# Two more tiles of the first adaLN sums moved to TensorE, and expert up weights loaded by halves of 4 MB

**Profiler page.** One profiled execution on the slowest core, in us unless ns is written; L12 is line 12 of the kernel. 1 busy time (PEld: TensorE's weight loads), 2 busy tenths in 40 slices (PEclk: granted clock), 3 DMA queues, 4 the chain that ended last, 5 costly groups with the idle time before them and its releaser, 6 DMA issues.

```text
span 1763.2 us, 25439 instructions
## 1 busy us (share of the span) xinstructions
PE 1700.7 (96%) x10263; PEld 1000.1 (57%) x10264; DVE 957.7 (54%) x1188; ACT 392.2 (22%) x513; POOL 0.8 (0%) x5
## 2 busy tenths in 40 slices
PE   6999999999999999999999999999799999999996
PEld 6888567776777777786444444444344444444442
DVE  3564959867768588556343534343334353434344
ACT  3001034433333233444212212121101010101001
POOL 0000000000000000000000000000000000000000
PEclk8999999999999999999999999999999999999999
DMA  9987539888979788744999999999999999999996
GB/s 397 421 352 308 191 143 344 328 309 342 346 289 361 279 330 339 292 173 183 411 429 428 428 429 429 429 428 428 428 427 429 429 428 429 429 429 429 429 428 287
DMA packets 89701, 642.02 MB, mean 364 GB/s; under 512 B 5939, under 2 KB 6067, under 8 KB 49971
## 3 DMA queue, kind: packets, MB, share of 16 engines
q1 hardware_dynamic: 89218, 639.17, 88.6%
q0 software_dynamic: 144, 1.70, 0.2%
q10 hardware_dynamic: 290, 0.46, 0.1%
HBM read 639.21 MB, written 2.10 MB: 364 GB/s over the span
## 4 chain that ended last, share of the span: by engine, by line
PE 74%; DMA 19%; DVE 3%; issue 2%; DVEq 1%; ACT 0%; SPq 0%
PE ps L1024 18%; DMA ring<-in_exp_w 17%; PE ps L654 8%; PE ps L967 8%; PE ps L749 6%; PE ps L751 6%; PE ps L750 6%; PE ps L711 5%; PE ps L667 3%; PE ps L945 2%; PE ps L994 2%; PE ps L823 2%; PE ps L822 2%; PE ps L824 2%; DMA ring<-in_head_ada_w 1%
## 5 line engine op out<-in xcount | busy, mean ns | idle before, releaser
L1024 PE MATMUL ps<-ring 128*64 128x512 f32 x1968 | 447.1, 596 | 10.2 <-DMA ring<-in_exp_w 9.9
L1024 PEld LDWEIGHTS ps<-ring 128*64 128x64 f32 x1968 | 136.6, 137 | 275.5 <-issue 262.3
L1873 DVE SCALAR_TENSOR_TENSOR r_h<-ps,stat,r_h 128x1024 f32<-128x1024 f32 x124 | 153.6, 1279 | 126.7 <-PE ps L994 126.7
L1832 DVE TENSOR_TENSOR r_c<-ps,scale 128x512 f32<-128x512 f32 x64 | 44.3, 692 | 314.8 <-PE ps L945 305.6
L750 PE MATMUL ps<-g_lo,h_hi 128*128 128x512 f32 x512 | 199.4, 389 | 0.0
L749 PE MATMUL ps<-mix_hi,h_hi 128*128 128x512 f32 x384 | 156.6, 408 | 0.0
L1234 ACT ACTIVATE mix_hi<-ring 128x1024 fp32r<-128x1024 f32 x96 | 101.5, 1061 | 222.3 <-PE ps L751 222.3
L751 PE MATMUL ps<-mix_hi,h_lo 128*128 128x512 f32 x384 | 149.7, 390 | 0.0
L1384 ACT ACTIVATE y_hi<-ring 128x512 fp32r<-128x512 f32 x62 | 38.1, 631 | 468.7 <-DVE ring L1860 468.7
L1583 DVE SCALAR_TENSOR_TENSOR r_m<-ring,col,r_m 128x2048 f32<-128x2048 f32 x53 | 124.4, 2346 | 32.5 <-DMA ring<-in_ada_w 32.4
L654 PE MATMUL ps<-r_h,ring 128*128 128x256 f32 x640 | 140.2, 382 | 0.0
(11 more groups left out here) (285 smaller groups left out, 1736.4 us busy)
## 6 DMA issues: line engine op xcount, KB each, us to landing
ring<-in_exp_w SPq DMA_DIRECT2D x159, 2048.0 KB, 21.3
ring<-in_w_in SPq DMA_DIRECT2D x36, 2048.0 KB, 10.6
r_b<-in_exp_w SPq DMA_DIRECT2D x32, 2048.0 KB, 21.2
ring<-in_ada_w SPq DMA_DIRECT2D x56, 1024.0 KB, 8.0
ring<-in_head_w_in_w SPq DMA_DIRECT2D x20, 1024.0 KB, 14.8
ring<-in_w_o SPq DMA_DIRECT2D x8, 2048.0 KB, 9.4
ring<-in_head_ada_w SPq DMA_DIRECT2D x7, 2048.0 KB, 21.4
ring<-in_branch_w SPq DMA_DIRECT2D x6, 2048.0 KB, 8.4
```

Of the source, the lines that this page charges most:

```text
L1024: last = mm(ps[m * NWIN:(m + 1) * NWIN, 2, :], xe[:, k, :], w[:, o:o + F], start=(k == 0), stop=(k == KT - 1))
L1873: V.scalar_tensor_tensor(out=x1n, in0=ps[:, (6, 4)[t]:(6, 4)[t] + 2, :].rearrange("p b n -> p (b n)"), scalar=tok_w[:, t:t + 1], in1=x1n, ...
```

**Old kernel.**

- median of 3 runs: 1764.9 us (1763.28 to 1766.64)
- the profiled execution: 1765.03 us, of which its span is 1763.2 us
- PE busy: 1700.7 us (96%)
- DVE busy: 957.7 us (54%)
- mean granted TensorE clock: 0.991
- moved by DMA: 642.02 MB, mean 364 GB/s
- chain that ended last: PE 74%, DMA 19%

**Task.**

```
mod = c @ ada_w[l] + ada_b[l]
sh1, sc1, gt1, sh2, sc2, gt2 = jnp.split(mod, 6, axis=-1)
h = modulate(rmsnorm(x, norm1_g[l]), sh1, sc1)
u = h @ w_in[l]
...
x = x + gt1[:, None, :] * (merged @ w_o[l])
h2 = modulate(rmsnorm(x, norm2_g[l]), sh2, sc2)
x = x + gt2[:, None, :] * hier_moe(h2, ...)
```

**Change tried.** Part 0: tiles 2 and 3 go from DVE to PE, ahead of the transposes. PE now waits for all eight copies of the transposed `x` before tile 10, and a product of 512 columns (`warm(1)`) stands behind tile 10 and behind tile 15. Piece 3 of the weights, whose buffer tiles 0 to 3 lie in, waits for four sums of PE and for none of DVE.

Experts: the up weights lie in memory as two halves, each with 32 KB in a row for a partition. Passes 0 to 15 and pass 31 still load quarters (16 KB of such a row for a partition). Passes 16 to 30 load slots 0 and 1, and slots 2 and 3, with one transfer of 4 MB each; each waits until both its slots have been used. PE waits for a half ahead of quarter 0 and quarter 2.

```diff
-BY_PE = (0, 1, 10, 11, 15)
+BY_PE = (0, 1, 2, 3, 10, 11, 15)
...
                 if i >= ADA_FIRST:
-                    sp.wait_ge(acc_step, {3: 2, 4: 6, 5: 8}.get(i, 4 * (i - ADA_FIRST + 1)))
+                    if i > 3:
+                        sp.wait_ge(acc_step, {4: 4, 5: 6}.get(i, 4 * (i - ADA_FIRST + 1)))
                     if i < 7:
-                        sp.wait_ge(pe_summed, (2, 2, 4, 5)[i - 3])
+                        sp.wait_ge(pe_summed, (4, 4, 6, 7)[i - 3])
...
+            def load_half(e, h):
+
+                sp.dma_start(ring[:, 2 * h:2 * h + 2, :].rearrange("p s n -> p (s n)"),
+                             exp_w13[bass.ds(e, 1), h, :, :].rearrange("e p n -> (e p) n")).then_inc(half_in[h], 16)
...
+            def load_by_halves(p, e, prior):
+
+                sp.wait_ge(w13_used, 4 * p + 2)
+                load_half(e, 0)
+                for h in range(2):
+                    sp.wait_ge(w2_used, 4 * p + 2 * h + 2)
+                    load_w2(prior, h)
+                sp.wait_ge(w13_used, 4 * p + 4)
+                load_half(e, 1)
...
-                    load_pass(p, e, prior)
-            with sp.Fori(EARLY, NE) as e:
+                    load_by_halves(p, e, prior)
+            with sp.Fori(EARLY, NE - 1) as e:
                 p = e + more
                 prior = sp.value_load(etab[0:1, bass.ds(p - 1, 1)], min_val=0, max_val=NE - 1)
-                load_pass(p, e, prior)
+                load_by_halves(p, e, prior)
+            end_p = sp.value_load(ntab[0:1, 1:2], min_val=NE - 1, max_val=MAXPASS - 1)
+            load_pass(end_p, NE - 1, NE - 2)
...
-            sum_by_pe(0)
-            sum_by_pe(1)
+            for k in range(4):
+                sum_by_pe(k)
...
+            pe.wait_ge(xT_saved, 8)
             sum_by_pe(10)
+            warm(1)
             sum_by_pe(11)
-            pe.wait_ge(xT_saved, 8)
             sum_by_pe(15)
+            warm(1)
             head_sums(0)
             warm(2)
...
-            def first(p, with_second, buffers):
+            def first(p, with_second, buffers, by_halves=False):
                 for c in range(4):
                     if c % 2 == 0:
                         pe.wait_ge(xe_ready, 2 * p + c // 2 + 1)
-                    if not with_second and c == 0:
+                    if by_halves:
+                        if c % 2 == 0:
+                            pe.wait_ge(half_in[c // 2], 16 * p + 16)
+                    elif not with_second and c == 0:
...
-    given["exp_w13"] = _np.concatenate(up, axis=3)
+    quarters = _np.concatenate(up, axis=3).reshape(NE, 2, 2, P, 2 * 4 * F)
+    given["exp_w13"] = quarters.transpose(0, 1, 3, 2, 4).reshape(NE, 2, P, 2 * 2 * 4 * F)
```

More of the change, by code:

```diff
@@ L312, in build @@
         w13_in = [sem(f"w13_in{c}") for c in range(4)]
+        half_in = [sem(f"half_in{h}") for h in range(2)]
         w2_in = [sem(f"w2_in{i}") for i in range(2)]
@@ L513, in load_w13 @@
             def load_w13(e, c, buffer, landed):
-                sp.dma_start(buffer, exp_w13[bass.ds(e, 1), c, :, :].rearrange("e p n -> (e p) n")
+                o = c % 2 * SLOT
+                sp.dma_start(buffer, exp_w13[bass.ds(e, 1), c // 2, :, o:o + SLOT].rearrange("e p n -> (e p) n")
                              ).then_inc(landed, 16)
+            def load_half(e, h):
+                sp.dma_start(ring[:, 2 * h:2 * h + 2, :].rearrange("p s n -> p (s n)"),
+                             exp_w13[bass.ds(e, 1), h, :, :].rearrange("e p n -> (e p) n")).then_inc(half_in[h], 16)
             for c in (1, 2):
@@ L1045, in first_last @@
                         pe.wait_ge(xe_ready, 2 * p + c // 2 + 1)
-                    pe.wait_ge(w13_in[c], 16 * p + (16 if c else 0))
+                    pe.wait_ge(w13_in[c], 16 * EARLY + (16 if c else 0))
                     for kk in range(4):
@@ L1060, in _ @@
             pe.sem_inc(w13_used, 4)
+            for h in range(2):
+                for _ in range(2):
+                    pe.sem_inc(half_in[h], 8 * EARLY)
             pe.sem_inc(w2_used, 8)
@@ L1093, in _, with whole_pass @@
             first(0, False, early_buffers)
-            def whole_pass(p, buffers):
+            def whole_pass(p, buffers, by_halves=False):
                 pe.wait_ge(xe_ready, 2 * p + 1)
@@ L1100, in whole_pass @@
                 turn_windows(p)
-                first(p, True, buffers)
+                first(p, True, buffers, by_halves)
             with pe.Fori(1, EARLY) as p:
@@ L1111, in _ @@
                 with pe.If(p < more_end):
-                    whole_pass(p, late_buffers)
+                    whole_pass(p, late_buffers, True)
             with pe.Fori(EARLY, NE - 1) as e:
-                whole_pass(e + more, late_buffers)
+                whole_pass(e + more, late_buffers, True)
             pe.wait_ge(xe_ready, 2 * end_p + 1)
```

**After the run.** Slower: a run takes 0.64% more time than it did.

The changed kernel takes **1776.53 us** (median of 5 runs, 1776.16 to 1778.34); the kernel before takes 1764.9 us (median of 5 runs beside them, 1762.79 to 1766.64). The ratio is 1.0064, with a 95% interval of 1.005 to 1.0077. The change costs 11.6 us; the forecast was +5.7 us, 1770.7, in a range of 1765.0 to 1779.0. The profiled execution took 1776.96 us and has a span of 1775.1, 11.9 more than the 1763.2 of before.

A forecast was written before the change was run, and what follows sets the result against it. The prediction took PE's chain to bound the head and expert-weight loading at about 428 GB/s the rest. From 1765.03 us, +1.8 (head) - 1.5 (fewer transfers) + 3.4 (gap) + 2.0 (tail) gave 1770.7 us, range 1765.0 to 1779.0.

The forecast's parts named there:

- the head: Start of kernel: slow sums delay the transposes, then added products keep PE's clock high; +1.8 us, bounds +1.5 and +2.9.
- the gap: Switch from pass 15 to 16: halves wait for two slots during PE's pause, so the load queue empties; +3.4 us.
- the tail: Passes 30 and 31: PE starts quarter 2 one quarter later, partly recovered from waits; +2.0 us, bounds 1.5 and 2.3.
- a small saving: Passes 16 to 30: 30 transfers fewer, at 0.06 us a transfer beside the bytes; -1.5 us, bounds 0 and -1.7.
- Then, at full clock: Head from tile 10 at 31.2 us: all steps run at 2.4 GHz, so `w_in` products start at 42.0 us.
- the clock falls between the tiles: Rival, head: single products don't hold 2.4 GHz; +13.2 us, 1782.1 us, or 1776 if down half the time; chance 0.16.
- The term's upper bound (+2.9): Upper limit in us on the head's predicted cost of +1.8, drawn with the clock kept.
- 5.1 us: Head: time the kept clock would save in `head_sums`, `warm(2)`, tile 15 and the early `w_in` products, at 6.8 us cost.
- 1.74 us a tile: Head: full-clock price of a tile's sum on PE, from tiles 10 and 11 taking 3.47 us together in the profile.
- these covers: Head: piece 3, issued near 24.8 us, and DVE's part 1, 1.5 us early, were predicted to stay hidden behind PE.
- The rival that halves speed nothing: Passes 16 to 30: per-transfer time belongs to packets, so nothing is saved; 1772.2 us; chance counted within the forecast's 0.52.
- no gap: Rival, switch to pass 16: with PE's pause under 8.5 us or faster load issue, 3.4 us go; 1767.3 us; chance 0.12.

The follow-up runs named there:

- e11: Kernel before with only tiles 2 and 3 moved to PE ahead of the transposes, SP's waits matched; no added products or early wait: +4.8 us in the median.
- e6: Kernel before plus only the two single 512-column products and the earlier wait for ACT's copies; tiles 2 and 3 stay on DVE: +6.6 us.
- e7: e1 with two 512-column products behind each of tiles 10, 11 and 15 instead of one behind 10 and 15: less than 1 us from e1.
- e5: e1 without the two single 512-column products, early wait for the copies kept: gained nothing on e1.
- e1: Only the head's part of the change against the kernel before, up weights in quarters everywhere: 1772.32 us, ratio 1.0048.
- e2: Only the half-sized expert loads against the kernel before, head unchanged: 1770.12 us, ratio 1.0021.
- e4: Kernel before with the loop over seven possible extra passes left out on all engines: 1764.71 us, ratio 0.9999.
- e3: e2 with the loop over seven possible extra passes left out on all engines: 1764.42 us, ratio 0.999.
- e12: e2 with the extra-pass loop kept and one condition put ahead of it on every engine: 1765.21 us, ratio 0.9994.
- e8: Kernel before with DVE's mean_square first and single or double full-width products between all the head's steps: 1766.49 us, ratio 1.001.

**Why the prediction was right or wrong.**

**The sign and the parts.** Slower was forecast with 0.68, by the head, the gap and the tail against a small saving, and every one of the four is there. That 1776.5 us lies in the range is owed to the room that the range left for the rivals: the terms' own bounds ended at 1773.8, and the head broke them. In the spans the total was put 6.2 us too low (+5.7 against +11.9): 6.1 of it in the head, of which about 1.4 are the profiled execution's own (at pass 15 the four kernels with its head are 0.6 to 2.1 us later), and +1.0 at the gap, -0.6 in the saving, -0.3 in the tail.

**The head: the step that failed.** The sum had "Then, at full clock" for three tiles, two products, `head_sums` and `warm(2)` from 31.2 us on. Up to there it was right: the four tiles ran at the slow pace, the transposes start at 25.00 us (24.74 forecast) and tile 10 at 31.01 (31.2), and the tiles alone cost 4.1 us in e11 (3.9 forecast). Then the clock held for tile 10 and the product, and fell in tile 11. From 31.01 to 48.27 are 17.3 us, where full clock had 10.8. This is the rival "the clock falls between the tiles", with the clock down for most of the way: 1776 us "for half of it", and it came to 1776.5 with a worse gap. The rival had 0.16; its reason, that the clock had fallen during one-column products after the transposes, was in the trace, and the reason against it, that wide products are close by, was worth nothing: in e6 the clock fell at the first single product, and e7's pairs cost what they brought. The Trainium skill says in "TensorE: Matmul & The Clock Gate", Part 1, that the default state is throttled and that activity releases the throttle. Here the 64 instructions of one-column products ran for 13.79 us without a break at the slow pace, and the pace doubled only during the transposes.

The term's upper bound (+2.9) was no bound, since it was drawn with the clock kept; it should have held the half-speed price. And of the "5.1 us" that the products were to buy nothing came: e5, without them, takes the same time as e1.

A second error lies in what the sum stood on. The head of the profiled execution was 2.2 us faster than four others with the same code, and its "1.74 us a tile" for tiles 10 and 11 was a part of that: in e2 the two take about 4.7 us. The whole span was within 0.2 us of the median all the same, so that could not be seen from one execution: e4, without the loop, is 2.1 us later at pass 15 and only 1.2 us longer in all.

**Piece 3 and DVE.** Piece 3 was issued at 25.03 us, forecast 24.8, and part 1 of DVE never stands in the chain: these covers held. Its first load of 512 KB took 4.2 us on the empty queue and landed at 29.2, where 28.4 was forecast with the same latency that was too small at the gap.

**Fewer transfers: right, and too low.** Forecast 29.26 us a pass and -1.5; measured 29.22 and -2.1 (e3 against e4). A row of 32 KB goes out as one packet: 15 passes of 4 times 128 rows have become 2 times 128, 3,840 packets less of the 4,318 that the page has fewer. The rest, some 480, are small ones under 512 B (5,939 before, 5,460 after), 16 for each of the 30 transfers saved. The rival that halves speed nothing is excluded. Whether the transfers or the packets saved the time, no run separates.

**The gap: right in kind, too small.** Forecast 3.4 us with bounds of 3.2 and 3.6; measured 5.3 against an unbroken stream (after against e3), 4.4 net, since before had itself lost 0.9 there (441.61 against 440.73 of e4). Two terms were off. The latency of a 4 MB load on an empty queue was 3.7 us (13.4 less 9.73 of data; 4.0 in e2), not the 2.4 taken from loads of 2 MB and 256 KB. And the issue came 1.9 us behind the landing, not 1.1, since the second half landed 25.3 us after its issue and not 26.6 as in the earlier trace rows; the pause's length and PE's order were as forecast. The Trainium skill says in "DMA: Bandwidth & Descriptors", section "Rules for kernel authors", that a load should be issued early so that its fixed cost overlaps. The issues of e3, e12 and after agree, with 0, 1.0 and 5.3 us lost at issues 7.2 us early, 2.8 early and 1.9 late, while the page's fixed cost of about 2.0 us is short of the 3.7 seen here. The rival "no gap", which decides at a pause of 8.5 us, did not come about in the change, as the pause was 11.88; e12 with 6.77 is that case, and there 1.0 us stays.

**The tail: right, 0.3 too high.** Forecast +2.0. Between the landmarks of pass 30 and the end 3.2 us come back out of 4.9: +1.7. The two waits of the earlier trace rows went, as forecast.

**The sum.** In the spans: head +7.9 (at pass 15), saving -2.1, gap +4.4, tail +1.7, together +11.9.

**What to carry to other kernels.**

A price "at full clock" needs a row in which the clock holds under that very mix of work; where it fell under the same instructions before, the slow price belongs in the forecast and not in a rival. A transfer of double size waits for both its slots, so its cost is set at the one place where the queue runs nearly dry; count there how far ahead of the last landing it is issued. And before a stretch of a single trace is taken as the base of a sum, it should be seen whether another execution has it at the same place.

**What the runs showed that was not expected.**

- A loop whose seven turns do nothing, and the code behind it, hold PE for about 12 us (11.69 to 12.25 in before, after, e1 and e2); with one condition ahead of it 6.77, without it 0.6. By itself it costs the kernel before nothing that shows (e4: 0.9999), since the queue is full; it costs only who needs PE's progress there.
- With the clock at 2.4 GHz a tile of 16 one-column instructions takes 1.68 us, and 3.41 to 3.54 at 1.2 GHz. With one product of 512 columns between two such tiles the clock fell in after, e1, e6 and e8; with pairs it stayed up in e7, once it had come back.
- PE comes out of its pause at half speed. In after the granted clock is 0.54 over 1280 to 1290 us, and the first gather behind the pause takes 2.75 us where the next takes 1.78. From that gather to the end of quarter 1 it is 14.2 us in after and 13.1 in e4, which has no pause, so about 1 us of the late issue comes from this.
- In the kernel before, the stream at 428 GB/s loses 0.7 to 0.9 us around the pause (before and e1 against e4), though its queue is not empty; its window of 1270 to 1280 us has 420 GB/s. Why is open.
